# Value products of grouped-query and local attention with 64 moving columns in place of 128

**Trace summary.** The page is one execution under the profiler, slowest core; times in us unless marked ns, Lnnn a source line. Parts: engine busy times, 40 slices in busy tenths (PEclk is TensorE's granted clock), DMA queues, the critical chain, the costliest instruction groups (busy, mean ns, idle before and its releaser), DMA issues.

```text
span 2487.9 us, 42249 instructions
## 1 busy us (share of the span) xinstructions
PE 2159.3 (87%) x16831; PEld 1229.1 (49%) x16831; DVE 666.0 (27%) x1665; ACT 478.8 (19%) x1127; POOL 378.8 (15%) x505
## 2 busy tenths in 40 slices
PE   3888889688958999999993799999968999999991
PEld 3676665465434444444442567767543444444440
DVE  2333444443661100011004511211561110001105
ACT  1222222343001111111113422322201111111111
POOL 0000004100002222222211110010002222222211
PEclk8998999899978999999996899999978999999996
DMA  9643343202044999999995111230445999999983
GB/s 285 198 161 128 119 136 126 82 0 101 26 161 170 382 387 389 385 385 375 392 354 166 37 34 29 55 103 4 177 161 203 380 377 386 383 381 380 371 309 104
DMA packets 273256, 546.32 MB, mean 220 GB/s; under 512 B 28980, under 2 KB 67948, under 8 KB 271776
## 3 DMA queue, kind: packets, MB, share of 16 engines
q1 hardware_dynamic: 250080, 494.29, 55.0%
q0 software_dynamic: 17232, 26.94, 3.3%
q10 hardware_dynamic: 5872, 24.07, 2.8%
HBM read 541.92 MB, written 36.43 MB: 232 GB/s over the span
## 4 chain that ended last, share of the span: by engine, by line
PE 80%; DMA 7%; DVE 6%; issue 3%; ACT 3%; SPq 1%; POOL 1%; ACTq 0%; POOLq 0%; DVEq 0%; PEld 0%; PEldq 0%
PE PB L756 18%; PE PB L764 9%; PE PB L777 9%; PE PB L694 6%; PE PB L781 5%; PE PB L597 4%; PE PB L563 4%; DMA ROWS<-in_w_mod 4%; PE PB L655 3%; PE PB L505 3%; PE PB L581 3%; PE PB L644 2%; PE PB L647 2%; PE PB L458 2%; PE PB L521 2%
## 5 line engine op out<-in xcount | busy, mean ns | idle before, releaser
L756 PE MATMUL PB<-BIG,HT 128*64 128x512 f32 x2048 | 457.0, 599 | 0.0
L756 PEld LDWEIGHTS PB<-BIG,HT 128*64 128x64 f32 x2048 | 142.1, 138 | 270.0 <-issue 270.0
L777 PE MATMUL PB<-BIG,HT 128*64 128x512 f32 x1024 | 233.8, 598 | 1.1 <-ACT HT L1103 1.1
L764 PE MATMUL PB<-BIG,HT 128*32 128x256 f32 x4096 | 234.3, 380 | 0.0
L764 PEld LDWEIGHTS PB<-BIG,HT 128*32 128x32 f32 x4096 | 126.5, 110 | 89.0 <-issue 12.1
L505 PE MATMUL PB<-BIG,HT 128*128 128x256 f32 (+1 forms) x576 | 156.4, 426 | 9.4 <-issue 5.8
L597 PE MATMUL PB<-BIG 128*128 128x128 f32 x1184 | 159.8, 282 | 4.9 <-ACT BIG L1041 4.9
L597 PEld LDWEIGHTS PB<-BIG 128*128 128x128 f32 x1184 | 145.9, 195 | 13.8 <-ACT BIG L1041 8.1
L1684 DVE TENSOR_TENSOR HT<-HT,PB 128x256 f32<-128x256 f32 x64 | 27.0, 421 | 452.5 <-ACT HT L1097 452.5
L1280 POOL DMA_INDIRECT HT<-h_rows,IX x128 | 132.7, 1037 | 77.4 <-POOL IX L1277 53.0
L1289 POOL DMA_INDIRECT expert_rows<-OO,IY x128 | 129.0, 1008 | 74.5 <-POOL IY L1286 52.4
(11 more groups left out here) (214 smaller groups left out, 2384.2 us busy)
## 6 DMA issues: line engine op xcount, KB each, us to landing
BIG<-in_w SPq DMA_DIRECT2D x192, 2048.0 KB, 14.6
ROWS<-in_w_mod SPq DMA_DIRECT2D x20, 2048.0 KB, 8.4
BIG<-in_w_in_odd SPq DMA_DIRECT2D x24, 512.0 KB, 6.2
OO<-expert_rows ACTq DMA_DIRECT2D x10, 1024.0 KB, 4.9
BIG<-in_w_mod SPq DMA_DIRECT2D x4, 2048.0 KB, 18.3
BIG<-in_w_in_even SPq DMA_DIRECT2D x12, 512.0 KB, 6.4
ROWS<-mod_rows SPq DMA_DIRECT2D x12, 512.0 KB, 7.3
h_rows<-OO ACTq DMA_DIRECT2D x10, 512.0 KB, 2.7
```

What stands on the lines that cost most here:

```text
L756: last = mm(PB[CA * h:CA * (h + 1), 2 * u, :], XTA[u][:, at:at + CA], W13[u][:, :, k, 256 * h:256 * (h + 1)], start=k == 0, stop=k == KT - 1)
L764: last = mm(PB[CB * q:CB * (q + 1), 2 * u + 1, 0:256], XTB[u][:, at:at + CB], W13[u][:, :, k, P * q:P * (q + 1)], start=k == 0, stop=k == ...
L777: mm(PB[CA * h:CA * (h + 1), 6, :], HTA[u][:, at:at + CA], W2[u][:, f, 512 * h:512 * (h + 1)], start=f == 0, stop=f == 3)
```

**Timings so far.**

- time, median of 3 runs: 2480.11 us (2477.6 to 2487.79)
- profiled execution: its time, its span: 2489.64 us, 2487.9 us
- busy: TensorE matmul, weight load: 2159.3 us (87%), 1229.1 us (49%)
- busy: VectorE, ScalarE, GpSimd: 666.0, 478.8, 378.8 us
- mean granted TensorE clock: 0.936

**Task.**

```python
# layer 0, grouped-query heads: 8 query heads, 2 key/value heads, HEAD_DIM = 64
s = jnp.einsum('bqgrd,bkgd->bgrqk', q, k) * (HEAD_DIM ** -0.5)
p = softmax_f32(s).astype(v.dtype)
o = jnp.einsum('bgrqk,bkgd->bqgrd', p, v)
...
# layer 1, local attention: 16 heads of 64, a neighbourhood plus the context
p = softmax_f32(jnp.concatenate([s_nb, s_cx], axis=-1)).astype(v_l.dtype)
o = (jnp.einsum('bhqn,bqnhd->bqhd', p[..., :n_nbr], v_nb)
     + jnp.einsum('bhqk,bkhd->bqhd', p[..., n_nbr:], v_c))
```

**Change tried.** The value products of a unit in the phases with one map take the 64 columns of head s as moving operand and write the 64 columns of the PSUM bank that `outs` reads. The differential phase keeps 128.

```diff
@@ values(u), in attention(ph, i, keys, v, ...)
                     js, n0 = ph.jt(t)
+                    mine = slice(0, P) if ph.maps == 2 else slice(HD * s, HD * (s + 1))
                     if ph is PA and u == 0:
                         ph.wait(pe, "v_out", 2 * (i + 1))
                     for j, kt_ in enumerate(js):
 
-                        last = mm(PB[:, 6 + u % 2, 0:P], PT[:, u % 2, j, :], v[:, kt_, :],
+                        last = mm(PB[:, 6 + u % 2, mine], PT[:, u % 2, j, :], v[:, kt_, mine],
                                   start=j == 0, stop=j == len(js) - 1)
                     last.then_inc(ph.s("o"), 1)
```

**Predicted.** TensorE was taken to bound the local phase, mostly scores, transposes and exponentials the grouped-query phase; with weight loads setting the pace, only an earlier drain of 1 to 5 us remained, giving 2478 us, range 2462 to 2490 us.

**After the run.** The kernel now needs 0.54% more time.

| | before | after |
|---|---|---|
| time, median of 20 runs each | 2481.81 us (2477.6 to 2487.79) | 2493.43 us (2483.67 to 2513.94) |
| profiled execution: its time, its span | 2489.64, 2487.9 us | 2513.94, 2512.2 us |
| mean granted TensorE clock | 0.936 | 0.929 |

The ratio of the times is 1.0054, with a 95% interval of 1.0037 to 1.0071: the changed kernel is slower by some 12 us. Its times are also spread wider, over 30 us where those of before spread over 10.

What follows compares the result with a forecast made beforehand.

Steps and rivals of the forecast that it cites:

- The pace of the value products is set by the weight loads: Value products, both phases: loads start 0.11 us apart at 128 columns as at 36, so 64 columns will not lower pace.
- the last product of a unit ends about 0.05 us earlier: Unit's last matmul drains about 0.05 us earlier, once per iteration (12), perhaps for some of 112 units: 1 to 5 us.
- A granted clock that falls is the strongest way to slower: Local phase: clock falling to 0.50 loses 4.5 us in each of 8 iterations, giving 2515 us; slower by over 0.5%: 0.08.
- The pace was read from products of 36 columns elsewhere in the kernel: Local phase: if router's 36-column row misleads and pace halves, 64 units save about 0.45 us each, near 2450 us; chance 15%.

**Why the prediction of no change was wrong: the weight loads set the pace, and the thinner stream lowered the clock.**

The main cause: with half the moving columns in the grouped-query value products, TensorE spends more of that phase at the lower of its two granted clocks. The mean clock there fell from 0.89 to 0.80 and the phase grew from 156.5 to 167.2 us in the traces, one of each kernel; the kernel went from 2481.8 to 2493.4 us. With 64 columns in the grouped-query phase alone it took 2499.6 us (ratio 1.0065, interval 1.0041 to 1.0088); with 64 columns in the local phase alone 2481.9 us (0.9997); with 64 in both and sixteen otherwise useless matmuls of 512 columns in TensorE's idle stretches of the grouped-query phase 2476.4 us; with 16 columns in the grouped-query phase alone, the other 48 of each result left out, 2537.1 us.

- *The pace of the value products is set by the weight loads, so half the columns save nothing.* Right. Twelve records take 1.50, 1.45 and 1.41 us at full clock with 128, 64 and 16 columns. The Trainium skill, "TensorE: Matmul & The Clock Gate", section "LDWEIGHTS (loading the stationary operand)", states that a load's time goes by the number of weight columns P, as P / 1.2 ns. For 128 that is an estimate of 107 ns, and the 0.11 us from the start of one load to the next at full clock in this trace agrees.
- *What is left is that the last product of a unit ends about 0.05 us earlier, 1 to 5 us in all.* Its size was right in the local phase: nearly each of the eight units of an iteration gives it, an iteration is shorter by 0.35 us, and with 64 columns in the local phase alone that phase took 371.1 us in place of 373.8. In the grouped-query phase it gave nothing, since scores there wait for the exponential: at full clock they follow at 6.54 us with either width.
- *A granted clock that falls is the strongest way to slower, but unlikely (8% for all of slower), because a stretch of the grouped-query phase with TensorE busy only 4.88 of 7 us kept 1.00.* This is the step that failed; no term of the sum stood for it. The mechanism was named and then dismissed on the wrong measure, and it was priced in the wrong phase, the local one, at 36 us. The stretch cited was at full clock already, with 128 columns in its matmuls; what had to be asked was what keeps the clock up, and brings it back, once the stream is thinner. "Busy" in the profile does not tell: with 16 columns TensorE was busy for 24.77 of 26 us and was granted 0.50. The place was in the trace of before as well: the grouped-query phase was the one whose clock already fell in each iteration, with 34 us at the lower level, 33 us fewer than after; the local phase, where each iteration begins with some 28 us of projections without a wait, held 1.00 in seven of its eight iterations.
- *The pace was read from products of 36 columns elsewhere in the kernel; if they misled, it would halve and the time be near 2450 us.* They did not mislead: the pace stayed at 0.11 us.

That the streamed columns, and not the 64-wide form or where its halves lie, move the clock is borne out by three comparisons. Sixteen columns cost 56 us where 64 cost 12 to 18. Extra streams of 512 columns, with the 64-wide products left as they were, took the mean clock of the phase from 0.80 to 0.95 and the phase from 167.2 to 150.3 us. And with the same extra streams 64 and 128 columns end within 0.2 us of each other, 2476.4 and 2476.6 us, both below the kernel before (0.9977 and 0.9981). In the traces the length of the phase follows its time at the lower clock with one slope: relative to before, 33 us more of it cost 10.6 us (64 columns), 138 us more cost 49 us (16 columns), and 19 us less saved 6.3 us (64 columns and the extra matmuls, their own time included). That is about a third of the time at half speed and not half of it. A likely reason, not tested, is that part of TensorE's work here lies in the shadow of the softmax.

The Trainium skill, "TensorE: Matmul & The Clock Gate", section "What's actually happening", says that activity releases the throttle, the lower clock being the default. The trace agrees: the clock is down behind TensorE's waits at the start of an iteration and comes back during the denser work that follows. The Trainium skill, "TensorE: Matmul & The Clock Gate", section "HAM oscillation — how this bites in real kernels", tells of a clock lost at waits for transfers. Here the waits were for the softmax, of 2.1 us at most in the grouped-query phase, and they were only one way: with 16 columns the clock fell in the middle of matmuls, in a stretch with no wait longer than 0.51 us.

What stays open is how the columns of one group act on the next fall or return. In the trace after, the clock was down at the first scores in all four iterations, where before it was up in two, but came back late in two only. One iteration differs from the next in one trace (43.5 and 39.7 us in the changed kernel), and the changed kernel's times spread over 30 us, so a single execution says little on this.

**What to carry to other kernels.**

Before columns are cut from matmuls whose pace the weight loads set, look at the granted clock of that stage: the cut can save no time, and where the clock already dips it can lengthen the dips. Where a stage shows both idle stretches of TensorE and a mean clock under 1.00, matmuls in the idle stretches whose results nobody uses can pay: sixteen of 512 columns took 5 us off the kernel before, a gain just clear of its scatter (ratio 0.9981, interval 0.9964 to 0.9999). A high busy share of TensorE is no sign that the clock will hold: 24.77 busy us of 26 went with 0.50 here.

**What the runs showed of the hardware that was not expected.**

- The granted clock fell to 0.50 in a stretch where matmul records covered 24.77 of 26 us, in a stream of float32 matmuls with 128x128 weights and 16 moving columns, between transposes and scores.
- Float32 matmul records, each with a load of 128x128 weights, follow each other at about 0.11 us at full clock with 16, 36, 64 and 128 columns alike, and at nearly twice that at half clock (2.58 us for twelve with 16 columns, against 1.41): the pace of the weight loads slows with the clock as well.
